# An encoder block with routed experts: the first block's selection in four parts, and six projection tiles between its first gathers

**Trace summary.** How to read it: one execution, slowest core, us unless ns; L and a number is a source line. 1 busy time by engine, 2 the same in 40 slices (tenths; PEclk the granted TensorE clock), 3 DMA queues, 4 the chain that set the end, 5 groups by cost and what they waited for, 6 DMA issues and landing times.

```text
span 1788.2 us, 15589 instructions
## 1 busy us (share of the span) xinstructions
PE 1355.9 (76%) x4828; PEld 795.7 (44%) x4828; DVE 1319.7 (74%) x3007; ACT 389.0 (22%) x897; POOL 591.9 (33%) x518
## 2 busy tenths in 40 slices
PE   8998857988998776498788675888677776655554
PEld 7865653865664652144376232344464321111111
DVE  2514279778777388968767897889668979888887
ACT  0133121113432121355111222544101220000000
POOL 0000023324333133343343443435324446544440
PEclk9999988989999888698899987899889888777777
DMA  7544349989899977899999999999999999999995
GB/s 275 235 141 163 117 187 423 421 348 394 346 373 406 386 308 294 360 406 378 419 418 419 420 418 420 393 398 402 416 417 421 422 421 422 421 422 422 421 421 235
DMA packets 98979, 649.65 MB, mean 363 GB/s; under 512 B 10448, under 2 KB 11984, under 8 KB 23248
## 3 DMA queue, kind: packets, MB, share of 16 engines
q0 software_dynamic: 73728, 536.90, 73.3%
q1 hardware_dynamic: 25168, 111.76, 15.9%
HBM read 646.52 MB, written 2.10 MB: 363 GB/s over the span
## 4 chain that ended last, share of the span: by engine, by line
PE 39%; DVE 29%; DMA 24%; issue 4%; ACT 3%; POOL 1%; DVEq 0%; SPq 0%; POOLq 0%; ACTq 0%
DMA ring<-in_uv,idx 13%; PE psum L1409 11%; DVE ring L951 11%; PE psum L1219 9%; DMA proj<-in_w_chunks 6%; PE psum L1370 5%; PE psum L1204 4%; DVE y_dve L973 3%; DMA proj<-in_uv,idx 3%; DMA wbuf<-in_w_chunks 2%; PE psum L1275 2%; DVE proj L951 2%; PE psum L1337 2%; PE psum L1349 1%; PE psum L1304 1%
## 5 line engine op out<-in xcount | busy, mean ns | idle before, releaser
L640 POOL DMA_INDIRECT ring<-in_uv,idx x439 | 504.4, 1149 | 1051.8 <-PE psum L1409 676.7
L1409 PE MATMUL psum<-ring,proj 128*128 128x512 f32 x1108 | 595.6, 685 | 245.2 <-DVE proj L968 132.4
L951 DVE CUSTOM_DVE_ANT_0 ring<-ring,h 128x1024 f32<-128x1024 f32 x439 | 521.8, 1222 | 70.1 <-DMA ring<-in_uv,idx 66.3
L1409 PEld LDWEIGHTS psum<-ring,proj 128*128 128x128 f32 x1108 | 227.1, 215 | 575.8 <-issue 239.1
L1136 ACT ACTIVATE gelu<-dots 128x2 f32<-128x2 f32 x256 | 51.4, 203 | 824.2 <-DVE dots L951 823.8
L973 DVE SCALAR_TENSOR_TENSOR y_dve<-ring,wts,y_dve 128x1024 f32<-128x1024 f32 x162 | 207.4, 1280 | 2.0
L1409 PE MATMUL psum<-proj 128*128 128x512 f32 x172 | 102.4, 727 | 58.7 <-DVE proj L968 48.2
L1219 PE MATMUL psum<-wbuf,proj 128*128 128x256 f32 x576 | 131.3, 383 | 0.0
L640 POOL DMA_INDIRECT proj<-in_uv,idx x73 | 87.1, 1193 | 108.4 <-PE psum L1409 88.1
L1219 PEld LDWEIGHTS psum<-wbuf,proj 128*128 128x128 f32 x576 | 108.9, 192 | 20.7 <-issue 5.6
L773 DVE TENSOR_REDUCE negmax<-psum 128x1 f32<-128x512 f32 x64 | 42.7, 688 | 90.3 <-PE psum L1275 89.9
(11 more groups left out here) (175 smaller groups left out, 1398.7 us busy)
## 6 DMA issues: line engine op xcount, KB each, us to landing
wbuf<-in_w_chunks SPq DMA_DIRECT2D x28, 1024.0 KB, 20.1
proj<-in_w_chunks SPq DMA_DIRECT2D x26, 1024.0 KB, 18.6
ring<-in_w_in SPq DMA_DIRECT2D x17, 1024.0 KB, 9.9
wbuf<-in_w_in SPq DMA_DIRECT2D x12, 1024.0 KB, 9.1
ring<-in_w_chunks SPq DMA_DIRECT2D x10, 1024.0 KB, 5.0
ring<-in_uv,idx POOLq DMA_INDIRECT x439, 14.5
work<-in_w_chunks SPq DMA_DIRECT2D x16, 256.0 KB, 16.1
ring<-in_xT SPq DMA_DIRECT2D x4, 512.0 KB, 6.8
```

Source lines behind the costliest of these rows:

```text
L640: nc.gpsimd.indirect_dma_start(out=slot(n), out_offset=None, in_=uv_d, in_offset=bass.IndirectOffsetOnAxis(ap=idx[c % 2][:, i:i + 1], axis ...
L951: ins = v.tensor_tensor_reduce(out=u, in0=u, in1=h[B // BATCHES % 2][:], scale=1.0, scalar=0.0, op0=ALU.mult, op1=ALU.add, accum_out=dots[ ...
L1409: ins = t_.matmul(bank[j][:], diag_of(n), slot(n)[:, D + j * 512:D + (j + 1) * 512], start=False, stop=False, skip_group_check=True)
```

**Timings so far.**

- median of 3 runs: 1789.32 us (1789.27 to 1790.06)
- the profiled execution, its own time: 1790.02 us
- its span: 1788.2 us
- mean granted TensorE clock, as a share of full speed: 0.88
- PE, DVE busy: 1355.9 us (76%), 1319.7 us (74%)
- POOL, ACT busy: 591.9 us (33%), 389.0 us (22%)
- transfers, mean over the span: 649.65 MB, 363 GB/s
- chain that ended last: PE 39%, DVE 29%, DMA 24%, issue 4%, ACT 3%, POOL 1%

**Computes.**

```python
def peer_ffn(h, w_query, sub_keys, u_table, v_table):
    q = (hf @ w_query).reshape(T, PEER_HEADS, 2, PEER_HALF)
    s = jnp.einsum('thid,hind->thin', q, sub_keys).astype(jnp.float32)
    sv, si = lax.top_k(s, PEER_TOPK)
    cand = (sv[:, :, 0, :, None] + sv[:, :, 1, None, :]).reshape(T, PEER_HEADS, PEER_TOPK * PEER_TOPK)
    cv, ci = lax.top_k(cand, PEER_TOPK)
    i1 = jnp.take_along_axis(si[:, :, 0, :], ci // PEER_TOPK, axis=-1)
    i2 = jnp.take_along_axis(si[:, :, 1, :], ci % PEER_TOPK, axis=-1)
    experts = i1 * PEER_N_KEYS + i2
    gates = jax.nn.softmax(cv, axis=-1)
    ...
        u = jnp.take(u_table, eb, axis=0)
        a = jnp.einsum('td,thkd->thk', hb, u).astype(jnp.float32)
        w = jax.nn.gelu(a, approximate=False) * gb
        vv = jnp.take(v_table, eb, axis=0)
        return jnp.einsum('thk,thkd->td', w.astype(hb.dtype), vv)
```

**Modification.** For block 0 the selection runs in four parts of two heads instead of two parts of four; the other blocks keep two parts. GpSimd no longer waits for all query weights ahead of block 0's gathers, but for the weights that lay in the slot it fills. Two of the eight late pieces (six tiles and their copies) move into `FIRST_ORDER` between the "E" places, three later pieces are loaded into parts of `proj` before block 0's attention, and block 1's round uses two more places (those behind query0 and query1), so that the stage of late tiles has 12 batches instead of 16. In `choose` the one-hot table and the key indices are bfloat16 in place of float32.

```diff
-USED = "-xxxxxxxxxxx--x-x--xx-x-x-x-x-x-"
+USED = "-xxxxxxxxxxx--x-xxxxx-x-x-x-x-x-"
...
-                  "ln1_rows", "ln1", "h_tiles", "h_copy", "query0", "qq_copy0", "keys0", "query1", "s_copy0", "qq_copy1", "keys1",
-                  "query2", "s_copy1", "top0", "qq_copy2", "keys2", "query3", "top1", "cand0", "best0", "s_copy2",
-                  "qq_copy3", "keys3", "s_copy3", "begin", "chooseA0", "exp0", "chooseB0", "chooseC0", "top2", "E",
-                  "top3", "cand1", "E", "best1", "E", "chooseA1", "exp1", "chooseB1", "E", "chooseC1"])
+                  "ln1_rows", "ln1", "h_tiles", "h_copy", "query0", "qq_copy0", "keys0", "query1", "s_copy0", "top0",
+                  "qq_copy1", "keys1", "cand0", "best0", "query2", "s_copy1", "chooseA0", "exp0", "chooseB0",
+                  "chooseC0", "qq_copy2", "keys2", "top1", "cand1", "best1", "query3", "s_copy2", "qq_copy3", "keys3",
+                  "s_copy3", "chooseA1", "exp1", "chooseB1", "chooseC1", "begin", "early_tile0", "E", "early_copy0",
+                  "top2", "early_tile1", "E", "early_copy1", "early_tile2", "cand2", "best2", "early_copy2",
+                  "early_tile3", "chooseA2", "exp2", "E", "early_copy3", "chooseB2", "early_tile4", "chooseC2",
+                  "early_copy4", "top3", "E", "early_tile5", "cand3", "best3", "early_copy5", "chooseA3", "exp3",
+                  "chooseB3", "chooseC3"])
 EARLY = 2 * FIRST_ORDER.count("E")
-LATE_PIECES = 8
+EARLY_PIECES, LATE_PIECES = 2, 8
+DONE = EARLY + 2 * (LATE_PIECES - EARLY_PIECES)
...
+        def late_home(p):
+            if 2 <= p <= 4:
+                c = (p - 1) * COLS + QA + D
+                return proj[:, c:c + 2048]
+            return wbuf[:, p % 2, :]
...
+        def heads_of(b, n):
+            return (2 * n, 2) if b == 0 else (4 * n, 4)
...
+        def eq_of(h0, nh):
+            at = h0 // 4 * 1024 + h0 % 4 * 256
+            return work[:, at:at + nh * 128].bitcast(BF16).rearrange("p (k a) -> p k a", a=TOPK)
...
+            sp.wait_ge(kT_ready, 5)
+            for p in (2, 3, 4):
+                load_late(p)
...
-            pool.wait_ge(query_ready, 8)
-
             for c in range(NB):
-                for half in range(2):
-                    pool.wait_ge(chosen, 2 * c + half + 1)
+                for part in range(parts(c)):
+                    h0, nh = heads_of(c, part)
+                    pool.wait_ge(chosen, all_parts(c) + part + 1)
...
+                        elif ("slot", slot_no[n]) in FIRST_HOME:
+                            m = max(m for m in range(N_W) if FIRST_HOME[m] == ("slot", slot_no[n]))
+                            if m >= QUERY_W:
+                                pool.wait_ge(query_ready, m - QUERY_W + 1)
+                            else:
+                                pool.wait_ge(outproj_ready, 4)
...
-            for p in range(LATE_PIECES):
-                j = p % 2
-                pe.wait_ge(late_landed[j], p // 2 * 16 + 16)
+            for p in range(EARLY_PIECES, LATE_PIECES):
                 for tb in range(1, NB):
-                    pe.wait_ge(late_tiles_copied, p * LATE + tb)
-                    tile_of(bank[1 + 3 * j + tb][:, 0:CW], xT_late[:, tb - 1], late_piece(p), KV_CH + p
-                            ).then_inc(late_tiles_ready, 1)
+                    late_tile(p, tb)
```

More of the change, by code:

```diff
@@ L73 @@
 DVE_STEPS = 210
+FIRST_DVE_STEPS = 254
 FIN_STEPS = 5
@@ L254, in build, with parts, all_parts, cand_of @@
         s = W(0, 2048).rearrange("p (t n) -> p t n", t=HI)
[L258 to L263, removed]
+        def heads_of(b, n):
+            return (2 * n, 2) if b == 0 else (4 * n, 4)
+        def parts(b):
+            return 4 if b == 0 else 2
+        def all_parts(b):
+            return sum(parts(c) for c in range(b))
+        def cand_of(h0, nh):
+            at = (2 + h0 // 4) * 1024 + h0 % 4 * 256
+            return work[:, at:at + nh * CANDS].rearrange("p (h n) -> p h n", h=nh)
+        def eq_of(h0, nh):
+            at = h0 // 4 * 1024 + h0 % 4 * 256
+            return work[:, at:at + nh * 128].bitcast(BF16).rearrange("p (k a) -> p k a", a=TOPK)
+        def small(h0, nh, i):
+            at = (2 + h0 // 4) * 1024 + h0 % 4 * 256 + i * nh * TOPK
+            return work[:, at:at + nh * TOPK]
         y_out = W(5)
@@ L279, in build @@
         xT_late_landed = sem("xT_late_landed")
-        late_landed = [sem("late_landed0"), sem("late_landed1")]
+        late_landed = [sem(f"late_landed{p}") for p in range(QG_CH)]
         late_tiles_ready = sem("late_tiles_ready")
@@ L452, in build @@
         first_block(lambda name, b: None, count)
-        for B in range(EARLY, EARLY + 2 * LATE_PIECES):
+        for B in range(EARLY, DONE):
             count(B, LATE_BY_DVE)
         for b in range(1, NB):
-            in_order(lambda name, b: None, lambda B: None, count, b, EARLY + 2 * LATE_PIECES if b == 1 else 0)
+            in_order(lambda name, b: None, lambda B: None, count, b, DONE if b == 1 else 0)
         for B in range((NB - 1) * BATCHES, NB * BATCHES):
@@ L466, in build @@
                      lambda B: taken.extend(gathers_of(B)), lambda B, by_dve: None, b,
-                     EARLY + 2 * LATE_PIECES if b == 1 else 0)
+                     DONE if b == 1 else 0)
         free = collections.deque(range(RING))
@@ L574, in store, with load_late @@
                 sp.dma_start(out_d[ds(c * P, P), :], y_out).then_inc(out_stored, 16)
+            def load_late(p):
+                sp.dma_start(late_home(p), win_d[(KV_CH + p) * P:(KV_CH + p + 1) * P, :]).then_inc(late_landed[p], 16)
             sp.sem_inc(out_stored, 16)
@@ L597, in _ @@
             load_sub_keys(0, 3)
[L598 to L605, removed]
+            for p, used in ((0, 5), (1, 6)):
+                sp.wait_ge(query_ready, used)
+                load_late(p)
+            for p, done in [(6, 1), (5, 2)] + [(p, p - 1) for p in range(7, QG_CH)]:
+                sp.wait_ge(late_tiles_ready, done * LATE)
+                load_late(p)
             def round_(b, before):
@@ L624, in _ @@
             nc.gpsimd.memset(zeros[:], 0.0).then_inc(constants_set, 1)
-            pool.wait_ge(query_ready, 8)
             for c in range(NB):
-                for half in range(2):
-                    pool.wait_ge(chosen, 2 * c + half + 1)
+                for part in range(parts(c)):
+                    h0, nh = heads_of(c, part)
+                    pool.wait_ge(chosen, all_parts(c) + part + 1)
                     pool.sem_inc(waits_passed, 1)
-                    for i in range(half * SLOTS // 2, (half + 1) * SLOTS // 2):
+                    for i in range(h0 * TOPK, (h0 + nh) * TOPK):
                         n = c * SLOTS + i
@@ L799, in stages @@
                 if name == "rope":
-                    hold["steps"] = Steps(dve, dve_step, b * DVE_STEPS)
+                    hold["steps"] = Steps(dve, dve_step, FIRST_DVE_STEPS + (b - 1) * DVE_STEPS if b else 0)
                 steps = hold["steps"]
@@ L878, in stages @@
                 elif name.startswith("cand"):
-                    n = int(name[-1])
+                    h0, nh = heads_of(b, int(name[-1]))
+                    table = cand_of(h0, nh)
                     steps.wait()
[L882 to L889, removed]
+                    of = sv[:].rearrange("p (h i) k -> p h i k", i=2)[:, h0:h0 + nh]
+                    va, vb = of[:, :, 0, :], of[:, :, 1, :]
+                    steps.did(v.tensor_tensor(table[:, :, 0:16], va[:, :, 0:1].to_broadcast([P, nh, 16]), vb, ALU.add))
+                    steps.did(v.tensor_tensor(table[:, :, 16:72].rearrange("p h (a b) -> p h a b", a=7),
+                                              va[:, :, 1:8].unsqueeze(3).to_broadcast([P, nh, 7, 8]),
+                                              vb[:, :, 0:8].unsqueeze(2).to_broadcast([P, nh, 7, 8]), ALU.add))
+                    steps.alone(v.tensor_tensor(table[:, :, 72:80], va[:, :, 8:16],
+                                                vb[:, :, 0:1].to_broadcast([P, nh, 8]), ALU.add))
                 elif name.startswith("best"):
                     steps.pass_wait()
-                    n = int(name[-1])
-                    top16(steps, lambda j: cand[n][:, j - 4 * n, :], lambda j: cv[:, j, :], lambda j: ci[:, j, :],
-                          range(4 * n, 4 * n + 4))
+                    h0, nh = heads_of(b, int(name[-1]))
+                    top16(steps, lambda j: cand_of(h0, nh)[:, j - h0, :], lambda j: cv[:, j, :], lambda j: ci[:, j, :],
+                          range(h0, h0 + nh))
                 elif name.startswith("choose"):
@@ L898, in choose @@
             def choose(steps, b, part, n):
[L900 to L906, removed]
+                h0, nh = heads_of(b, n)
+                hs, cols, size = slice(h0, h0 + nh), slice(h0 * TOPK, (h0 + nh) * TOPK), nh * TOPK
+                pa, pb = small(h0, nh, 0).bitcast(U32), small(h0, nh, 1).bitcast(U32)
```

(82 more changed lines are left out.)

**After the run.** The edit saved 0.69% of the run time.

The changed kernel takes 1776.49 us, the median of four runs (1775.13 to 1778.64), beside 1789.69 us for the kernel before in the same job. The ratio is 0.9931 with a 95% interval of 0.9916 to 0.9946, so it is 13.2 us faster. The profiled executions differ by 14.9 us (1773.3 beside 1788.2 us of span). In the jobs of the experiments the kernel before took 1790.54 us (job of the first four; one of its 11 executions took 7157.34 us and the ratios leave it out) and 1788.04 us (job of the last), and each experiment's ratio is to the kernel before in its own job.

What follows compares the result with a forecast made beforehand. It took VectorE's selection, with transfers resting, to bound block 0's tail, and TensorE the late-tile stage. 28 us won before block 1's round less 12 us lost in it made 16 us: 1773 us, between 1763 and 1784.

Steps and rivals of the forecast that it cites:

- The late stage loses two pieces, 24.2 us: Late-tile stage, where TensorE is the chain: two pieces of 12.08 us each move into block 0's tail, 24.2 us less.
- The hidden landing of the first gathers, at most 5.6 us, leaves about 4 us: Block 0's tail: gathers asked for after two heads instead of four hide a 5.6 us wait; about 4 us is left.
- The two terms called cancelling: Block 0's tail: two more selection parts cost VectorE about 2.5 us each; the bfloat16 product may give part back.
- Together 28 us earlier into the round: Start of block 1's round: the shorter late stage and the hidden landing together bring it 28 us earlier.
- The round gives 12 us back for its eight more gathers: Block 1's round, beside its query projections: eight gathers, about 8.4 MB or 20 us at 422 GB/s, lose 12 us.
- VectorE's added work: Block 1's round: four more batches add about 17 us to VectorE's 20 us of idle time.
- Transfers pass the rest on to the end: Behind block 1's round: transfers bound the time and pass on the gain of 28 - 12 = 16 us.

Runs made afterwards that it cites:

- the first four: Against the changed kernel: new selection without tiles, 1782.2 us; tiles with selection as before, 1778.2; ScalarE's exps ahead of copies, 1767.9; product in float32, 1779.42.
- the last: Changed kernel with GpSimd again waiting for all eight query weights before block 0's first gather: 1780.1 us, a ratio of 0.9956 to the kernel before.

**Why the prediction was right in time and wrong in two of its terms.**

The main cause of the 13.2 us is that TensorE, the engine that bounds the stage of late tiles, does two of the eight projection pieces in the tail of block 0 (the end of that block's selection), where it had waited. Each piece with its sum costs 12.08 us before and after. With the tiles moved alone, and the selection as before, the kernel took 1778.2 us, a ratio of 0.9923 (0.9897 to 0.9948). With the new selection alone it took 1782.2 us, 0.9954 (0.9939 to 0.9969). Both would have made 0.9877; the changed kernel has 0.9931, because it also brought a stall of its own. With that stall taken out by a new order of ScalarE's program, the kernel took 1767.9 us, 0.9879 (0.9855 to 0.9903).

The prediction forecast 1773 us, between 1763 and 1784, as 28 us won before block 1's round and 12 us lost in it.

- **The late stage loses two pieces, 24.2 us.** Right. With the tiles alone, block 1's attention starts 21.1 us earlier, behind a tail that had become 3.1 us longer: 24.2 in sum. The size holds, the tenth is partly chance, as the tail's last sums ran at different granted clocks in the two (0.71 in the kernel before, 1.00 with the tiles alone).
- **The hidden landing of the first gathers, at most 5.6 us, leaves about 4 us, since more parts and a faster product cancel.** Right in size: with the new selection alone attention starts 4.6 us earlier. What it is made of was not separated. With the changed kernel's gathers held back until the last query weights, the last sums of the tail start 6.4 us later, and attention 4.5 us later, as TensorE's sums then ran at a higher granted clock. The two terms called cancelling did not cancel in VectorE's work: from 200 us to block 1's attention it is busy 157.88 us, beside 153.68 us with the tiles alone, 4.2 us more, and 160.13 us with the product in float32, so that the product gave back 2.25 us of 6.45 us.
- **Together 28 us earlier into the round.** Wrong: 20.8 us. The step counted VectorE's and TensorE's work in the tail and left out ScalarE's order. ScalarE runs its program in sequence, and the exp of a selection part stood behind the copy of an early tile. At 308 us it had waited 10.13 us for TensorE's tile, while the exp's input was ready since 300.9 us; VectorE then waited 4.07 us for the exp and TensorE 2.43 us for VectorE, and TensorE's next sum took 3.58 us instead of 1.72 us. With the exps of the last two parts moved ahead of two such copies and nothing else, attention starts 7.1 us earlier, 27.9 us before that of the kernel before, and the time is 1767.9 us. The stall at 308 us makes 4.3 of the 7.1 us; 1.8 us come from the exp of the part before, and 0.9 us from sums that ran faster.
- **The round gives 12 us back for its eight more gathers.** Right in mechanism, wrong in size: in block 1's query projections (600 to 650 us) the transfers run at 420 GB/s instead of 322 GB/s, and the long waits for weights in the chain grow from 41.5 to 56.1 us. VectorE's added work was well sized too: the round's busy time grows by 17.4 us with the product in float32, where 17 us were counted. The loss was sized too high. The round grew by 6.0 us in all. The eight gathers cost 7.8 us with the bfloat16 product on both sides (326.0 us beside 318.2 us with the new selection alone) and 10.6 us with float32 on both sides (the tiles alone beside the kernel before). The bfloat16 product, which the prediction counted in the tail only, stands in the later blocks' selections too: 693 ns instead of 1224 ns, four times in a block, 2.1 us. The round is 1.7 us shorter with the new selection alone than in the kernel before, and 3.9 us shorter in the changed kernel than with its product in float32. In that last pair about 2 us had arisen before the first product of the round started, and the float32 execution was 4.7 us above its median; what makes them was not settled.
- **Transfers pass the rest on to the end.** Right: 14.8 us at the start of block 2 and 14.9 us at the end of the profiled execution; the medians differ by 13.2 us.

So the gain, 13.2 us beside a forecast of 16 us, came out within 3 us by luck: two errors went against each other, 7 us too much won before the round, and 6 us too much lost in it.

The Trainium skill's page "VectorE: DVE Perf Modes", section "What auto-detection actually checks", says that VectorE takes a two-fold mode where every tensor is 16 bits wide with a step of one element. The trace agrees for the product, whose tensors are all bfloat16 (693 ns instead of 1224 ns), and for the comparison beside it as well, which writes bfloat16 from float32 inputs and keeps its 1225 ns.

**What to carry to other kernels.**

When work is moved into another engine's idle time, list every engine that it passes through: a tile for TensorE is also a copy in ScalarE's program, and whatever stands behind that copy waits for TensorE. Put a short operation that another engine waits for ahead of a copy that itself waits, as long as the copy's buffer is not needed at once. When the parts of a change, measured alone, add up to more than the whole, look for a wait that only the combination has; here it was worth 8.6 us beside the change's 13.2 us.

**What the runs showed of the hardware.**

- A product of 128x1024 elements took 1224 ns with float32 and 693 ns with bfloat16 on both sides, one of 128x512 took 692 and 425 ns. The comparison with float32 inputs and a bfloat16 output stayed at 1225 ns, and the sum over a bfloat16 input at 1220 ns: of the three converted operations only the product became faster.
- The exp's table load took 1.28 us, and the exp began 0.01 us after it. The Trainium skill's page "ScalarE: Activation LUTs", section "What ACT_TABLE_LOAD costs", states about 1283 ns for the load and about 1380 ns of drain beside it. The trace agrees on the load. It does not show the drain: between the copy that ended at 308.38 us and the exp at 309.70 us there is room for the load alone, and here the measurement decides.
- Four matmuls that took 1.72 us elsewhere took 3.58 us after TensorE had waited 2.43 us, in a stretch of 4 us with a mean granted clock of 0.61, between its two levels. The wait alone does not decide it: with the gathers held back the same four matmuls came after the same 2.43 us of waiting, took 1.98 us and had a granted clock of 1.00. What sets the two apart is not shown. Of the 7.1 us that the two moved exps won, 1.9 us are that.
